# The memory's values of the first later layer, made in the last steps of its attention

**Profiler page.** The page is one execution under the profiler, slowest core; times in us unless marked ns, Lnnn a source line. Parts: engine busy times, 40 slices in busy tenths (PEclk is TensorE's granted clock), DMA queues, the critical chain, the costliest instruction groups (busy, mean ns, idle before and its releaser), DMA issues.

```text
span 731.0 us, 11753 instructions
## 1 busy us (share of the span) xinstructions
PE 663.6 (91%) x4597; PEld 517.0 (71%) x4598; DVE 351.8 (48%) x810; ACT 329.9 (45%) x775; POOL 42.2 (6%) x54
## 2 busy tenths in 40 slices
PE   6989999998899999969796999898979999989986
PEld 4968998688645356525262689877859898778876
DVE  1543656645330121011010557887755588877733
ACT  3466655531120122111120354778855547779642
POOL 5001000000000000000000322000000020100000
PEclk9999999999999999998898999999979999999989
DMA  9977323199999999999999857044533170262301
GB/s 260 342 248 238 129 67 117 49 334 382 363 378 414 411 415 410 415 410 415 414 372 411 277 172 228 2 137 152 170 119 116 34 256 1 77 213 77 97 1 58
DMA packets 94617, 167.83 MB, mean 230 GB/s; under 512 B 4222, under 2 KB 75648, under 8 KB 90464
## 3 DMA queue, kind: packets, MB, share of 16 engines
q1 hardware_dynamic: 92272, 160.88, 61.3%
q0 software_dynamic: 2160, 6.09, 2.5%
q10 hardware_dynamic: 128, 0.08, 0.0%
HBM read 165.95 MB, written 1.07 MB: 228 GB/s over the span
## 4 chain that ended last, share of the span: by engine, by line
PE 61%; SPq 12%; DVE 8%; DMA 7%; ACT 7%; issue 3%; DVEq 0%; ACTq 0%
PE psum L897 11%; SPq L773 11%; PE psum L898 10%; PE psum L899 10%; PE psum L940 4%; PE psum L1300 4%; PE psum L1256 3%; DMA ring<-in_w_expert_down_dram 3%; PE psum L1190 2%; DMA ring<-in_w_expert_up_dram 2%; PE psum L1315 2%; PE psum L1032 2%; PE psum L1237 2%; SPq L776 2%; DMA ring<-in_w_in_dram 2%
## 5 line engine op out<-in xcount | busy, mean ns | idle before, releaser
L897 PE MATMUL psum<-a_high,w_high 128*128 128x256 f32 x512 | 150.1, 293 | 7.6 <-DVE w_low L2289 4.6
L898 PE MATMUL psum<-x_low,w_high 128*128 128x256 f32 x512 | 145.4, 284 | 0.0
L899 PE MATMUL psum<-a_high,w_low 128*128 128x256 f32 x512 | 145.3, 284 | 0.0
L2289 DVE TENSOR_TENSOR w_low<-ring,w_high 128x1024 fp32r<-128x1024 f32 (+1 forms) x76 | 107.8, 1430 | 15.1 <-ACT w_high L1637 15.1
L897 PEld LDWEIGHTS psum<-a_high,w_high 128*128 128x128 f32 x512 | 98.5, 192 | 17.5 <-issue 6.9
L1637 ACT ACTIVATE w_high<-ring 128x1024 fp32r<-128x1024 f32 (+1 forms) x79 | 96.1, 1221 | 12.6 <-DMA ring<-in_w_in_dram 9.3
L898 PEld LDWEIGHTS psum<-x_low,w_high 128*128 128x128 f32 x512 | 98.7, 193 | 0.2
L899 PEld LDWEIGHTS psum<-a_high,w_low 128*128 128x128 f32 x512 | 98.7, 193 | 0.0
L1300 PE MATMUL psum<-ring,q_c 128*32 128x512 f32 x344 | 57.6, 685 | 16.8 <-DMA ring<-in_w_expert_up_dram 10.8
L897 PE MATMUL psum<-w_high,a_high 128*128 128x256 f32 x240 | 70.4, 294 | 0.0
L898 PE MATMUL psum<-w_low,a_high 128*128 128x256 f32 x240 | 69.3, 289 | 0.0
(11 more groups left out here) (330 smaller groups left out, 1139.6 us busy)
## 6 DMA issues: line engine op xcount, KB each, us to landing
ring<-in_w_in_dram SPq DMA_DIRECT2D x36, 1024.0 KB, 8.5
ring<-in_w_expert_gate_dram SPq DMA_DIRECT2D x43, 512.0 KB, 12.9
ring<-in_w_expert_up_dram SPq DMA_DIRECT2D x43, 512.0 KB, 13.8
ring<-in_w_expert_down_dram SPq DMA_DIRECT2D x21, 1024.0 KB, 18.0
ring<-in_w_out_dram SPq DMA_DIRECT2D x12, 1024.0 KB, 5.4
ring<-in_w_mem_kv_dram SPq DMA_DIRECT2D x4, 1024.0 KB, 12.0
probsT<-in_w_expert_down_dram SPq DMA_DIRECT2D x3, 1024.0 KB, 17.3
values<-in_w_expert_down_dram SPq DMA_DIRECT2D x3, 1024.0 KB, 17.4
```

The costliest lines, as they stand in the source:

```text
L897: pe.matmul(dst, left[0], right[0], start=first, stop=False)
L898: pe.matmul(dst, left[0], right[1], start=False, stop=False)
L899: return pe.matmul(dst, left[1], right[0], start=False, stop=last)
L2289: dve.tensor_tensor(w_l, raw_of(n), as_f32(w_h), ALU.subtract).then_inc(lows, 1)
```

**Timings so far.**

| | before |
|---|---|
| time, median of 3 runs | 739.88 us (731.13 to 739.99) |
| the profiled execution | 732.91 us, span 731.0 us |
| TensorE busy | 663.6 us, 91% |
| VectorE, ScalarE, GpSimd busy | 351.8, 329.9, 42.2 us |
| mean granted TensorE clock | 0.968 of full speed |
| chain that ended last | TensorE 61%, queue of SyncE 12%, VectorE 8%, transfers 7%, ScalarE 7% |

**Reference program.**

```python
for l in range(DEPTH_2):                        # 2 later layers
    h = rms_norm_2(x, pre_norm[l])
    proj = h @ w_in[l]
    ...
    mkv = rms_norm_2(mem, mem_norm[l]) @ w_mem_kv[l]
    mk, mv = jnp.split(mkv, 2, axis=-1)
    ...
    sm = jnp.einsum('bhsd,bhmd->bhsm', mq, mk).astype(jnp.float32) * HEAD_DIM ** -0.5
    pm = jax.nn.softmax(sm, axis=-1)
    om = jnp.einsum('bhsm,bhmd->bhsd', pm.astype(mv.dtype), mv)
    ...
    y = jnp.concatenate([oa, ob, om], axis=-1) @ w_out[l]
    x = x + rms_norm_2(y, post_norm[l])
```

**Change tried.** For l = 0 the two `mv` jobs leave the opening and stand in steps 13 and 14, as for l = 1; their weight (`mem_v0`) is loaded behind the projection's weights. ScalarE's two `start_layer` calls, which were tied to the first `mv` and the first `xt2`, are tied to the first `xt2` of their own half. GpSimd starts the load of the post-norm rows before the second layer's rotations, not before the first's.

```diff
 for _l in range(LAYERS):
     _in = [f"in{_l}_{n}" for n in LOAD_ORDER2]
-    ITEMS += ([f"mem_k{_l}", f"mem_v{_l}"] + _in if _l == 0 else [f"mem_k{_l}"] + _in + [f"mem_v{_l}"])
+    ITEMS += [f"mem_k{_l}"] + _in + [f"mem_v{_l}"]
     ITEMS += [f"out{_l}_{s}" for s in range(4)]
...
         if l == 0:
-            jobs = [("mk", l, 0), ("mk", l, 1), ("mv", l, 0)] + turned[0] + turned[1] + [("mv", l, 1)]
+            jobs = [("mk", l, 0), ("mk", l, 1)] + turned[0] + turned[1]
         else:
             jobs = turned[0] + [("mk", l, 0)] + turned[1] + [("mk", l, 1)]
...
-        if l:
-            for tt in range(2):
-                behind[13 + tt].append(("mv", l, tt))
+        for tt in range(2):
+            behind[13 + tt].append(("mv", l, tt))
...
-            pool.wait_ge(p_ready, JOB[("mv", 0, 1)] + 1)
-            for n in range(LAYERS):
-                pool.dma_start(post_row[:, n, :], ins["post_norm_2"][n].partition_broadcast(P)
-                               ).then_inc(post_in, 16)

             for n, (l, t) in enumerate(ROPES):
+                if n == len(ROPES) // LAYERS:
+                    pool.wait_ge(p_ready, JOB[("mv", 0, 1)] + 1)
+                    for m in range(LAYERS):
+                        pool.dma_start(post_row[:, m, :], ins["post_norm_2"][m].partition_broadcast(P)
+                                       ).then_inc(post_in, 16)
                 pool.wait_ge(p_act, taken(JOB[("tile2", l, t)]))
...
-                    if job == ("mv", 0, 0):
+                    if job == ("xt2", 0, 0, 0):
                         start_layer(0, 0)
-                    if job == ("xt2", 0, 0, 0):
+                    if job == ("xt2", 0, 1, 0):
                         start_layer(0, 1)
```

**Forecast.** Where the change acts, TensorE was taken to set the time while it has work, otherwise a chain through ScalarE and VectorE. 4.5 + 2 gave about 6.5 us slower, on 731 or 740: 745 us, range 735 to 752.

**After the run.** The edit cost 1.0% of the run time.

| | before | after |
|---|---|---|
| time, median of 6 runs each | 731.93 us (729.27 to 739.99) | 740.19 us (739.78 to 741.05) |
| ratio after/before | | 1.0105, 95% interval 1.0072 to 1.0138 |
| the profiled execution: time, span | 732.91, 731.0 us | 739.97, 738.2 us |
| TensorE, VectorE, ScalarE busy | 663.6, 351.8, 329.9 us | 661.2, 351.8, 330.2 us |
| mean granted TensorE clock | 0.968 | 0.972 |

The account below looks back on a forecast made before the run.

Parts of the forecast that it names:

- That taking the products out of the opening brings nothing: Opening of first later layer: products hold 3.47 and 3.72 us of the chain, yet first tile starts near 430.5, against 430.59.
- That the clock falls in the opening, for 1 to 3 us, taken as 2: Opening: TensorE has only transposes, about 4 of 12 us, so its granted clock falls and 1 to 3 us are lost.
- That the last steps cost 4.5 us: First later layer's last steps: 4.5 us more for 7.3 us of products, read from the second layer's 25.7 against 21.2.
- The way to the other side: Products keep the last steps' clock up, winning back 3 us, and the opening starts 3.5 us earlier; then about 738 us.
- The sum: Whole kernel: 4.5 us in the last steps plus 2 in the opening, about 6.5 us slower, 0.9%.
- The level: Whole time: three times before lie at 731 and 740, the sum may stand on either; 745 us taken, range 735 to 752.
- The post-norm rows: Post-norm rows, loaded later, should still arrive in time.

**Why the prediction was right, and where it was off.**

The kernel went from 731.9 to 740.2 us, 1.05% slower. The main cause is that the two value products of the first later layer, 7.3 us of TensorE, were put into the layer's last attention steps, where TensorE has little idle time ahead of them to fill: up to the next M head's output product it is now busy nearly all the time, and that part grew from 5.49 to 11.16 us. Those last steps as a whole grew by 4.6 us (13.08 to 17.65). The second cause is the opening, which they left: it grew by 2.9 us (11.78 to 14.65, measured from the end of the memory's keys to the first tile of the projection) although 7.2 us of its chain of waits had gone. The second one could have been avoided: with both of ScalarE's starts ahead of the first transposes and all else as changed, this stretch took 8.87 us, 5.8 less, and the kernel was only 0.3% slower than the one before (ratio 1.0028, interval 0.999 to 1.0066).

**That taking the products out of the opening brings nothing.** The prediction said that the first tile would start as soon after the keys as before, because TensorE would wait for the input anyway, and because ScalarE's start of the second half had moved behind the first half's two copies. Right, and the runs take it apart. With ScalarE's order put back and nothing else, the stretch fell to 8.87 us; so 2.9 us were to be had. With the order as changed, and idle time filled by products that nobody reads, so that the clock stayed full, it took 11.57 us against 11.78 before: the late call takes 2.7 of the 2.9 us away. In the kernel before with the products cut to an eighth, the stretch is also 8.87: the 7.2 us on the chain were worth 2.9, and the rest was filler. Both kernels at 8.87 ran this stretch at a full clock, which is in part luck (see the last section).

**That the clock falls in the opening, for 1 to 3 us, taken as 2.** Right in kind, but too small: this is the step that was off. The granted clock fell to 0.74 and 0.70 in the two stretches with the transposes (both levels, 2.4 and 1.2 GHz, are in them), and the transposes took 3.57 and 3.42 us and not 1.95 and 2.02. This cost 3.1 us: 14.65 against 11.57 with filler products in the idle 2.60 and 3.57 us. The Trainium skill, "TensorE: Matmul & The Clock Gate", section "What's actually happening", says that the low rate is the default and that activity is what lifts it; by that rule the products in the opening were more than filler, they kept the rest of it fast. The traces agree in part: the clock was 1.00 in this opening with the products in it and in both kernels with filler, and half under the transposes in both profiles of the changed kernel. But it was also 1.00 with the products cut to an eighth, and with ScalarE's order put back and no products at all. So idle time brought the half clock in some profiles and not in others, and that the whole products were needed against it is not shown.

**That the last steps cost 4.5 us.** Right: 4.6, with some luck in the decimals. It was read from the second later layer, which always had its products in those steps: 25.7 us from a like point where the first layer took 21.2. After the change the first layer took 25.6. At a full clock the price is 5.5 us: the last steps took 11.84 us in the kernel with the products cut to an eighth in the opening, and 17.31 in the one that has them in the last steps and ScalarE's starts together; the whole times of these two differ by 5.0. The 4.6 is lower because the kernel before ran its last steps at a clock of 0.72, which made 13.08 us of 11.84. The reading from the second layer had the same mix in it: its end went at 0.77 and the first layer's at 0.50.

**The way to the other side**, that the products hold the clock up in the last steps and win back 3 us there, and that the opening starts 3.5 us earlier. The clock over the last steps did rise, from 0.72 to 0.94, but a clock of 1.00 also came there with no products in them, so that they lifted it is not shown; and all that the low clock took in the kernel before is 1.2 us (13.08 less 11.84), not 3. The opening had 2.9 us to give, and the late call took 2.7 of them.

**The sum.** 4.5 + 2 = 6.5 us was forecast, 8.3 us measured between the medians. The stages give 7.5 (4.6 + 2.9). The term that was mis-sized is the opening's clock, 2 for 3.1 us. The start of the first tile, put at no gain, gave 0.2 us (11.78 to 11.57 at a full clock). The rest is spread, in the one pair of profiles: the stages behind came out 0.7 and 1.2 us shorter in the changed kernel's, and 1.8 us more lay ahead of the change, where no line is different.

**The level.** The forecast of 745 us was 5 too high though the difference was too small, because the three times before (731, 740, 740) left open from where to count; six put the median at 731.9. The range of 735 to 752 held, but it is wide enough for a loss of 3 us as for one of 20, so it says little of the mechanism.

**The post-norm rows**, loaded later, were to arrive in time, and cost nothing that shows: the stage from the output product to the next transposes took 23.92 us, and 24.66 before; at a full clock it took 23.36 with the late load and 23.35 with the early one.

**What to carry to other kernels.**

Work that sits on the chain of waits isn't yet work that costs: ask what the engine would have waited for without it, and then what its absence does to the clock. Work with loose bounds belongs where its engine idles; a neighbouring layer that already has the new order gives a good first price of a move (4.5 us read, 4.6 measured), but look at the clock in both stretches: with it full in both, the price was 5.5. When a call is tied to a job that goes away, look where it lands in its engine's own order: here two lines of ScalarE's order took back 2.7 of the 2.9 us that the opening had to give. And when a piece of work is cut to price it, look at what takes its place: with the products cut in the last steps, a split of 2.28 us on VectorE then set the time of the last step, and 6.4 us less of products took only 3.3 us off the stage.

**What the runs showed of the hardware.**

The same idle time of 2.60 us ahead of the first transposes was followed by the half clock in three profiles (two of the changed kernel, and the one with the products cut in the last steps: 3.57, 3.50 and 3.49 us of transposes) and by the full clock in one (ScalarE's order put back, 2.04 us). It was full as well behind 2.17 us of idle time, with the products cut in the opening. Nothing that was edited differs ahead of this point between the changed kernel and the one with the order put back but the place of ScalarE's second start, so the half clock in the first transposes is not the late call's doing. The 8.87 us hold some luck: with one bunch of transposes at 3.57 us, about 1.5 more, I would estimate 10.4. Then the late call, with what it does to the clock, would have cost 4.3 of the 5.8 us between 14.65 and 8.87.

Whole times can spread by more than the change is worth in stages far ahead of it. Windows from 180 to 200 us, of the kernel with the order put back and then of the kernel before:

```profile
180.00:200.00 20.00, 17.97 (x70) 15.63 (x68) 8.40 (x29) 2.87 (x7) 0.00 (x0) 0.60 1.05 383
```

```profile
180.00:200.00 20.00, 18.14 (x123) 14.40 (x125) 7.47 (x41) 2.09 (x5) 0.00 (x0) 0.95 1.08 367
```

At a clock of 0.60 TensorE did 70 products there and not 123. The kernel with the order put back was 4.7 us behind at the start of this stretch (the same instruction of ScalarE at 182.39 and 177.67 us) and 10.3 behind at its end (213.01 and 202.71); the keys began at 421.5 us and not at 411.7. That is more than the whole effect of the change. So neither difference of these two profiles is the price of what was edited: as a whole the kernel with the order put back is 6.9 us longer (737.9 against 731.0), from the keys' end on it is 2.8 us shorter (309.4 against 312.2). Its two edited stages give -2.9 and +4.2 us, 1.3 in all; the other stages ran at a fuller clock. The medians on one chip give 2.9 us (735.49 - 732.58), with an interval of the ratio that still holds 1.
